# First mixer of block 2: operand in place, inverse between input pieces, group norm by token tile

### What does this kernel compute?

```python
def diff_rwkv_mixer(h, w_in, w_out, ...):
    z = h @ w_in                                  # 1024 x 3328
    za, zb = z[..., :A_COLS], z[..., A_COLS:]
    oa = rms_norm(diff_attention(qa, ka, va, lam), subln) * (1.0 - lam_init)   # 4 heads, 2 maps each
    ob, v_b = rwkv7_time_mix(zb, ...)
    return concatenate([oa, ob], axis=-1) @ w_out, v_b

def rwkv7_time_mix(zb, ...):
    r, k, v, xw, xa, xg = split(token_shift(zb, mu))
    w = -softplus(-(w0 + tanh(xw) @ w_up)) - 0.5;  decay = exp(-exp(w))
    a = sigmoid(a0 + xa @ a_up);  g = sigmoid(xg) @ g_up
    kk = k * k_k;  kk = kk / max(sqrt(sum(kk * kk)), 1e-12)      # by head of 64
    k = k * (1.0 + (a - 1.0) * k_a)
    # per token: S = S * decay - (S kk) (kk * a)^T + v k^T;  y = S r
    y = head_group_norm(rwkv7_recurrence(r, decay, k, v, kk, a), ln_w, ln_b)
    return (y + sum(r * k * r_k) * v) * g, v
```

### What was edited?

The combined operand QR no longer lies over HH/HL: its two halves are the buffers of KK and r, multiplied in place. The input columns are ordered (v of attention, then) low-rank parts, k, r, attention q, attention k, v instead of low-rank, k, r, v, q, k. The weight splits become a strand of their own with fixed turns. The triangles, the inverse, the gates and the bonus are laid out anew in turns, from turn 10 on; attention starts in turn 17 with two PSUM banks for scores instead of three. The group norm runs by token tile, tile 0 inside the chunks; two of the four output products of attention are placed between the last ones of the time mix. MA (attention's high and low parts) lies in the lower ring, so one weight load of the next feed-forward waits for its last reader.

```diff
@@ load of the next feed-forward's weights
+            if (s, blk) == (1, 1):
+                w.wait_ge(E.at("m0_pe", "attention", 1))
@@ class Rwkv
-    COLUMNS = ((1024, 512), (3072, 256), (2048, 512), (1536, 512), (2560, 512), (0, 512), (512, 512))
+    COLUMNS = ((1024, 512), (3072, 256), (2048, 512), (1536, 512), (0, 512), (512, 512), (2560, 512))
-    CHAIN, ATTENTION = 2, 22
+    CHAIN, ATTENTION = 1, 17
+    SPLIT_AT = ((0, 0, ("mix0", 2048)), (2, 3, ("mix0", 1536)), (6, 7, ("mix0", 0)), (12, 13, ("mix0", 512)), (16, 17, ("mix0", 2560)),
+                (20, 21, ("out0", 0)), (25, 26, ("out0", 1)))
-        self.QR = M.at("QR", seam.at_h, (4, 4, 2, 64))
+        self.QR = bufs[:, 0:6:5, :].rearrange("p i (a b) -> p i a b", a=4)
+        self.MA = [L.at("m0_AH", L.top - D, (4, 256), F32R), L.at("m0_AL", at_s2, (4, 256), F32R)]
+    def splits(self, part, e, w):
+        for turn in range(27):
+            for first, second, name in self.SPLIT_AT:
+                for q, at in ((0, first), (1, second)):
+                    if at == turn:
+                        part(e, w, name, (q,))
+            yield
@@ sp
-        w.wait_ge(*S.E.end(*DIF, "dif_const"))
+        w.wait_ge(*S.E.end(*DIF, "dif_const"), S.E.at("rwk_pe", "inv", 2))
@@ pe
-        for half, t in ((0, 0), (1, 0), (0, 1), (1, 1)):
-            self.pe_out(e, w, self.MB, 1, half, t).then_inc(*E.up("m0_pe", "y", t, half))
+        for half in range(2):
+            self.pe_out(e, w, self.MB, 1, half, 0).then_inc(*E.up("m0_pe", "y", 0, half))
+        for half in range(2):
+            self.pe_out(e, w, self.MA, 0, half, 1).then_inc(*E.up("m0_pe", "attention", half))
+        for half in range(2):
+            self.pe_out(e, w, self.MB, 1, half, 1).then_inc(*E.up("m0_pe", "y", 1, half))
@@ pe_rwkv, right after kkr
+        self.product(e, w, "l", ...)
+        yield
+        triangles("gb", self.BT, [E.at(D_, "qr")], 0, 1, 2, 3)
+        yield
+        self.product(e, w, "a2", ...)
+        yield
+        self.product(e, w, "a2t", ...)
...
@@ pe_chunks
+            if c == 2:
+                self.pe_var(e, w, 0)
...
+                if c == 1:
+                    self.pe_mean(e, w, 0)
@@ dve_rwkv
-        w.wait_ge(E.at(A_, "p1"), E.at(A_, "p0"), E.at("used", ("mix0", 512)))
-        for p in range(4):
-            v.tensor_tensor(self.QR[:, p, :, 0, :], c4(self.KK, p), c4(self.P1, p), ALU.mult)
-            ins = v.tensor_tensor(self.QR[:, p, :, 1, :], c4(self.r, p), c4(self.P0, p), ALU.mult)
-        ins.then_inc(*E.up(D_, "qr"))
+        v.tensor_tensor(self.KK, self.KK, self.P1, ALU.mult).then_inc(*E.up(D_, "qr0"))
...
+        v.tensor_tensor(self.r, self.r, self.P0, ALU.mult).then_inc(*E.up(D_, "qr"))
@@ act, the group norm's deviation, now by token tile
+    def act_deviation(self, a, w, t):
+        S, E, sq = self.S, self.S.E, self.tile(self.SQ, t)
         a.preload_act_table_set("natural_log_exp_and_others")
+        w.wait_ge(E.at("rwk_pe", "var", t))
+        a.activation(sq, ..., ACT.Ln, scale=1.0 / 64, bias=S.eps_ln).then_inc(*E.up("rwk_act", "log", t))
+        w.wait_ge(E.at("rwk_act", "log", t))
+        a.activation(sq, sq, ACT.Exp, scale=-0.5).then_inc(*E.up("rwk_act", "dev", t))
```

More of the change, by code:

```diff
@@ L2424, in __init__ @@
         at1 = M.top
-        self.buf = [M.take(f"rw_buf{i}", D) for i in range(6)]
+        bufs = M.take("rw_buf", 6, D)
+        self.buf = [bufs[:, i, :] for i in range(6)]
+        self.QR = bufs[:, 0:6:5, :].rearrange("p i (a b) -> p i a b", a=4)
         at_g = M.top
@@ L2524, in pe_pieces @@
             wh, wl = S.parts.of(name, 8)
-            ps, free = B.take((4, 5) if j is None else (4, 5, 6, 7), ("mix0", c0, q), ("dif_act", "qk", c0, q) if j is None else ("rwk_dve", "zs", j))
+            ps, free = B.take((4, 5) if j is None else (4,) if c0 == 2560 else (4, 5, 6, 7), ("mix0", c0, q), ("dif_act", "qk", c0, q) if j is None else ("rwk_dve", "zs", j))
             c = slice(q * 128, (q + 1) * 128)
-            w.wait_ge(*(E.at(*f) for f in free), S.parts.ready(name))
-            mm3(e, ps[:, 0:256], [(wh[:, k, c], wl[:, k, c], self.HH[:, k, :], self.HL[:, k, :]) for k in range(8)]).then_inc(
-                *E.up("mix0_pe", c0, q))
+            w.wait_ge(*(E.at(*f) for f in free))
+            for part in range(2):
+                w.wait_ge(E.at("split_dve", name, part))
+                ins = mm3(e, ps[:, 0:256], [(wh[:, k, c], wl[:, k, c], self.HH[:, k, :], self.HL[:, k, :]) for k in range(4 * part, 4 * part + 4)],
+                          part == 0, part == 1)
+            ins.then_inc(*E.up("mix0_pe", c0, q))
             if last:
@@ L2539, in pe_dif @@
         S, E, B = self.S, self.S.E, self.S.B
-        three = (4, 5, 6)
+        two = (5, 6)
         U = self.units()
+        yield
         w.wait_ge(E.at("dif_act", "qk", 512, 3))
@@ L2545, in pe_dif @@
                 t, h = U[i - 1]
-                ps, free = B.take(three, ("dif", "pt", t, h), ("dif_act", "pt", t, h))
+                ps, free = B.take(two, ("dif", "pt", t, h), ("dif_act", "pt", t, h))
                 w.wait_ge(*(E.at(*f) for f in free), E.at("dif_dve", "p", t, h))
@@ L2555, in pe_dif @@
                     hp = HALF[mp]
-                    ps, free = B.take(three, ("dif", "s", t, h, mp), ("dif_dve", "s", t, h, mp))
+                    ps, free = B.take(two, ("dif", "s", t, h, mp), ("dif_dve", "s", t, h, mp))
                     w.wait_ge(*(E.at(*f) for f in free))
@@ L2572, in pe_dif @@
         yield
-        S.pe_columns(e, w, "dif_pe", ("oa",), halves(self.OA), 4, three, ("dif_dve", "dif_dve"), E.at("dif_dve", "oa"))
+        S.pe_columns(e, w, "dif_pe", ("oa",), halves(self.OA), 4, two, ("dif_dve", "dif_dve"), E.at("dif_dve", "oa"))
         yield
@@ L2577, in pe_dif @@
             w.wait_ge(*(E.at(*f) for f in B.freed.get(b, ())))
[L2578 to L2581, removed]
+        self.pe_out(e, w, self.MA, 0, 0, 0).then_inc(*E.up("m0_pe"))
+        yield
+        yield
+        self.pe_out(e, w, self.MA, 0, 1, 0).then_inc(*E.up("m0_pe"))
     def each(self, e, out, terms):
@@ L2610, in pe_rwkv, with triangles, gates @@
         D_, A_ = "rwk_dve", "rwk_act"
+        t, AD, both = self.tiles, (A_, D_), lambda key: (lambda c0: [E.at((A_, D_)[c0 // 2], key, c0)])
+        rows = lambda key, src, ready: self.product(e, w, key, (A_, A_), lambda h, c, p: src[h, p, 64 * c:64 * c + 64],
+                                                    lambda h, c, p: S.ident[h, h], lambda c0: [ready])
+        def triangles(key, src, ready, *cs):
+            for c in cs:
+                ps, free = B.take(four, ("rwk", key, c), (D_, key, c))
+                w.wait_ge(*(E.at(*f) for f in free), *ready)
+                self.each(e, ps.rearrange("p (a b) -> p a b", a=4), [
+                    (lambda h, p: src[h, p, 64 * c:64 * c + 64], lambda h, p: self.QR[h, :, p, 64 * c:64 * c + 64])]).then_inc(*E.up("rwk_pe", key, c))
+        def gates(*ps_):
+            for p in ps_:
+                ps, free = B.take(four, ("rwk", "g", p), (D_, "bg", p))
+                w.wait_ge(*(E.at(*f) for f in free), E.at(A_, "xg"))
+                e.matmul(ps[:, 0:256], self.gup[:, p * 128:(p + 1) * 128], self.XG, start=True, stop=True, skip_group_check=True).then_inc(
+                    *E.up("rwk_pe", "g", p))
+        yield
         w.wait_ge(*E.end("rwk_const"))
@@ L2634, in pe_rwkv @@
             for p in range(2):
-                for t in range(2):
-                    q = 8 * t + 2 * (2 * hf + p)
+                for tt in range(2):
+                    q = 8 * tt + 2 * (2 * hf + p)
                     for u in range(2):
-                        ins = e.matmul(ps[HALF[u], 256 * p + 128 * t:256 * p + 128 * t + 128],
+                        ins = e.matmul(ps[HALF[u], 256 * p + 128 * tt:256 * p + 128 * tt + 128],
                                        self.n16[:, q + u:q + u + 1].broadcast_to([128, 64]), S.ident, start=True, stop=True, skip_group_check=True)
@@ L2642, in pe_rwkv @@
         yield
+        self.product(e, w, "l", (D_, D_), lambda h, c, p: self.QR[h, 0, p, 64 * c:64 * c + 64], lambda h, c, p: self.BT[h, p, 64 * c:64 * c + 64],
+                     lambda c0: [E.at(D_, "qr0"), E.at(D_, "bt")])
         yield
+        triangles("gb", self.BT, [E.at(D_, "qr")], 0, 1, 2, 3)
         yield
+        self.product(e, w, "a2", AD, t(self.LdT), t(self.Ld), lambda c0: [E.at(D_, "l", c0), E.at(D_, "lt", c0)])
+        yield
+        self.product(e, w, "a2t", AD, t(self.Ld), t(self.LdT), lambda c0: [])
         for hf in range(2):
-            ps, free = B.take(four, ("rwk", "rk", hf), (D_, "bon", hf))
+            ps, free = B.take(four, ("rwk", "rk", hf), (A_, "rk", hf))
             w.wait_ge(*(E.at(*f) for f in free), E.at(D_, "rk"))
@@ L2649, in pe_rwkv @@
         yield
-        for p in range(4):
[L2651 to L2685, removed]
```

(128 more changed lines are left out.)

159 lines of the change are left out of this document (79 added, 80 removed).

### Where does the old version spend its time?

How to read it: one execution, slowest core, us unless ns; L and a number is a source line. 1 busy time by engine, 2 the same in 40 slices (tenths; PEclk the granted TensorE clock), 3 DMA queues, 4 the chain that set the end, 5 groups by cost and what they waited for, 6 DMA issues and landing times.

```text
span 2567.2 us, 36114 instructions
## 1 busy us (share of the span) xinstructions
PE 2108.1 (82%) x16306; PEld 1509.5 (59%) x16306; DVE 915.5 (36%) x1325; ACT 741.7 (29%) x1125; POOL 104.3 (4%) x140
## 2 busy tenths in 40 slices
PE   4998976666668866666669998888999999999999
PEld 2764642222224522222239987776998998977997
DVE  4655330000002410000035445556445444445533
ACT  3433310000001200000035445335445444454542
POOL 2100000000000000000001100000100100000010
PEclk8999987888789897888879999899999999999999
DMA  8369779999999499999985543223645645543542
GB/s 278 126 221 386 281 334 426 427 427 427 428 428 402 184 428 427 427 428 427 427 301 191 186 153 115 80 68 107 197 181 172 197 181 189 197 157 123 188 159 104
DMA packets 200026, 679.28 MB, mean 265 GB/s; under 512 B 7953, under 2 KB 101297, under 8 KB 175553
## 3 DMA queue, kind: packets, MB, share of 16 engines
q1 hardware_dynamic: 195328, 664.49, 66.5%
q0 software_dynamic: 2496, 7.24, 0.8%
q10 hardware_dynamic: 2048, 5.24, 0.6%
HBM read 675.90 MB, written 1.05 MB: 264 GB/s over the span
## 4 chain that ended last, share of the span: by engine, by line
PE 55%; DMA 34%; DVE 6%; ACT 3%; SPq 1%; issue 1%; DVEq 0%; ACTq 0%
PE ps L253 44%; DMA ring<-in_w_exp_gate 10%; DMA ring<-in_w_exp_down 10%; DMA ring<-in_w_exp_up 9%; DMA ring<-in_w_mod 4%; PE ps L1858 2%; DVE ring_r L679 2%; PE ps L2589 2%; PE ps L1873 1%; PE ps L782 1%; ACT ring_r L670 1%; PE ps L611 1%; DMA ring<-in_ffn_wgu 1%; SPq L698 1%; PE ps L620 1%
## 5 line engine op out<-in xcount | busy, mean ns | idle before, releaser
L253 PE MATMUL ps<-HH,ring_r 128*128 128x256 f32 x2720 | 538.5, 283 | 6.9 <-DVE ring_r L679 4.6
L253 PEld LDWEIGHTS ps<-HH,ring_r 128*128 128x128 f32 x2720 | 437.4, 190 | 10.9 <-DVE ring_r L679 5.7
L1858 PE MATMUL ps<-ring,XS 128*32 128x256 f32 x4096 | 292.9, 437 | 156.5 <-DMA ring<-in_w_exp_gate 107.4
L679 DVE TENSOR_TENSOR ring_r<-ring,ring_r 128x2048 fp32r<-128x2048 f32 (+2 forms) x152 | 325.8, 2185 | 175.2 <-ACT ring_r L670 175.0
L1858 PEld LDWEIGHTS ps<-ring,XS 128*32 128x32 f32 x4096 | 137.1, 122 | 341.0 <-DMA ring<-in_w_exp_gate 162.6
L253 PE MATMUL ps<-HL,ring_r 128*128 128x256 f32 x1136 | 320.1, 282 | 0.0
L670 ACT ACTIVATE ring_r<-ring 128x2048 fp32r<-128x2048 f32 (+2 forms) x152 | 268.6, 1822 | 143.2 <-PE ps L253 91.5
L1873 PE MATMUL ps<-ring,AT 128*32 128x512 f32 x960 | 160.4, 804 | 139.2 <-DMA ring<-in_w_exp_down 136.5
L2082 ACT ACTIVATE SG<-ps 128x256 f32<-128x256 f32 x32 | 12.3, 384 | 818.5 <-PE ps L1858 807.4
L253 PEld LDWEIGHTS ps<-HL,ring_r 128*128 128x128 f32 x1136 | 215.9, 190 | 0.6 <-issue 0.5
L1973 DVE TENSOR_TENSOR AA<-SG,ps 128x256 f32<-128x256 f32 x32 | 13.5, 421 | 515.4 <-PE ps L1858 515.4
(11 more groups left out here) (532 smaller groups left out, 2833.1 us busy)
## 6 DMA issues: line engine op xcount, KB each, us to landing
ring<-in_w_exp_gate SPq DMA_DIRECT2D x64, 2048.0 KB, 36.1
ring<-in_w_exp_up SPq DMA_DIRECT2D x64, 2048.0 KB, 36.1
ring<-in_w_exp_down SPq DMA_DIRECT2D x64, 2048.0 KB, 36.5
ring<-in_ffn_wgu SPq DMA_DIRECT2D x88, 1024.0 KB, 7.7
ring<-in_w_mod SPq DMA_DIRECT2D x24, 2048.0 KB, 13.9
ring<-in_ffn_wd SPq DMA_DIRECT2D x20, 2048.0 KB, 7.8
ring<-in_odd_w_in SPq DMA_DIRECT2D x12, 2048.0 KB, 7.8
ring<-in_even_w_in SPq DMA_DIRECT2D x6, 2048.0 KB, 7.7
```

Source lines behind the costliest of these rows:

```text
L253: ins = e.matmul(out, l, r, start=start and i == 0, stop=stop and i == n - 1, skip_group_check=True)
L679: v.tensor_tensor(lo[:, c], s[:, c], hi[:, c].bitcast(F32), ALU.subtract).then_inc(*E.up("split_dve", name, q))
L1858: ins = e.matmul(self.GU[which][32 * j:32 * j + 32, :], self.XS[:, 4 * hk + k, 32 * n:32 * n + 32], W[:, k, 256 * j:256 * j + 256], start= ...
```

### How long did it take before?

| | us |
|---|---|
| median of 3 runs | 2570.73 |
| the profiled execution, time | 2568.99 |
| its span on the core | 2567.2 |
| TensorE busy (matmul) | 2108.1 |
| VectorE busy | 915.5 |
| ScalarE busy | 741.7 |

### What was expected?

TensorE was taken to bound the stretch, lacking ready work. 20 us of idle time filled, plus 4 for a better clock, minus 2 for table loads and tail, made 22 us faster: 2549 us, range 2537 to 2561.

### What happened to the run time?

The kernel now needs 1.1% less time.

The kernel after the change took 2544.78 us (median of 4 runs, 2540.92 to 2545.83), the one before 2570.93 us on the same chip: a ratio of 0.9891, 95% interval 0.9877 to 0.9905, so 26 us faster.

A forecast was written before the change was run, and what follows sets the result against it.

The forecast's parts named there:

- TensorE bounds the stretch; what it lacks is ready work: First mixer of block 2, 1530 to 1765 us: TensorE idles 40.6 us; half, 20 us, taken as filled.
- A better clock gives back perhaps 4 us.: Same mixer, mean granted clock 0.91 before: a faster clock was to save perhaps 4 us beyond the filled idle time.
- Products stand between pieces, which hide the copies behind each product: Mixer's inverse: eleven of fifteen products between 2.85 us input pieces, hiding copies; part of the 20 us of idle time filled.
- The two gaps of 4.8 and 4.2 us in the preparation: Idle TensorE in the two stretches from 1570 to 1610 us, where the preparation runs beside the input pieces.
- About 6 us of work covers a wait of the same size: Mixer's end: six products after the last variance cover the group norm wait; most of its 9.65 us already in the 20.
- A tail in which recurrence and attention wait for one another: Mutual waiting in the mixer's tail, together with table loads of 1.28 us each: a loss of 2 us.
- The strongest way to the other side: Slow case: turns wait on three chains, a weight load comes late; kernel ends at 2578 us; chance of slower 0.05.
- The late second weight load: Next feed-forward's second weight load, held until attention's output products are done, comes late; part of the 2578 us slow case.
- every turn waits for the slowest of three chains: After the input pieces, attention, recurrence and group norm share each turn; part of the 2578 us slow case.
- 20 given back twice over: The slow case's loss: 20 us given back twice over, said to end the kernel at 2578 us.

### Why was the prediction right in time and wrong in cause?

**The main cause.** The mixer became 29.3 us shorter, and the largest single part is the preparation of the time mix, not the inverse. Four small products on VectorE (kk = k * k_k, later part of the operand QR) stood behind a weight split of 5.4 us, and TensorE waited 4.8 us for their square. Moved ahead of the split, in the kernel before and alone, they shortened the mixer from 229.1 to 219.9 us; moved back in the kernel after, they lengthened it from 199.8 to 210.0 us. Half of that is the wait, the rest mostly slow clock behind it. In medians of the whole time the same two moves show as 7.6 and 5.9 us, less than in the mixer of one profile each.

The other parts, in one order of undoing them: the bonus, gate and value-row products moved out of the input pieces gave 2.8 us more. Group norm by token tile gave 6.3 us (6.7 us with the inverse and attention late: 210.5 against 203.8). The inverse between the pieces together with the early attention gave 4.0 us (203.8 against 199.8). That leaves 29.3 - 9.2 - 2.8 - 6.7 - 4.0 = 6.6 us in the rest (column order, operand in place, the other small operations), which no run takes apart. The traces show two waits of TensorE that are gone with it, without showing what each is worth: 2.9 us on the operand that was written behind the last input piece, and 1.4 of 2.4 us on the low-rank input. Each weight split done in one turn instead of by halves in two showed nothing in the mixer (199.4 against 199.8), though the median time was 4.9 us lower; if anything, the halves don't help.

**"TensorE bounds the stretch; what it lacks is ready work", half of 40.6 us filled.** Right about the amount. Idle time fell by 24.9 us (40.6 to 15.7) where 20 were forecast.

**"A better clock gives back perhaps 4 us."** Right, 4.4 us of busy time for the same 2514 matmuls.

**"Products stand between pieces, which hide the copies behind each product", taken as the source of the 20 us.** Wrong, and this is the step that failed. With the inverse alone put back behind the pieces the mixer took 202.7 us, 2.9 more than after the change. The early inverse does bring the chunks forward, by 17.5 us, but then they share their turns with attention: 43.7 us instead of 30.2. Gain in one stretch was counted without asking what the next would wait for. The two gaps of 4.8 and 4.2 us in the preparation were read from the right rows and given to the wrong cure: their releasers are kk's square and the bonus operand. With the inverse, and the bonus with it, put back behind the pieces neither wait returned, so it was not the inverse that filled them.

**"About 6 us of work covers a wait of the same size" at the end.** Right in mechanism and size: with the group norm of both tiles put back behind the last chunk the mixer took 206.1 us, 6.3 more, and TensorE waited 6.0 us on it. It was counted inside the 20 us, so it didn't add.

**"A tail in which recurrence and attention wait for one another", with table loads: 2 us.** The mechanism was right and the size was off. The chunks' part takes 13.5 us more than with attention out of the way (43.7 against 30.2). The table loads are small: the profile has 8 in the mixer after against 7 before, 1.28 us each. The Trainium skill, "ScalarE: Activation LUTs", section "What ACT_TABLE_LOAD costs", gives the same 1283 ns and adds a drain of about 1380 ns to every switch. The trace of the kernel after doesn't show the drain: a load at 1552.23 us is followed by its operation at 1553.53 and the next load at 1553.96, 1.30 us for a switch.

**The strongest way to the other side** had two parts. The late second weight load for the next feed-forward didn't come: from the mixer's end to the feed-forward's first product it is 16.4 us after (1744.2 to 1760.6) and 16.5 us before (1768.2 to 1784.7), and from there to the end of the span the two kernels take the same time: 799.0 us from the mixer's end in both. That every turn waits for the slowest of three chains did come, in the 13.5 us above, and was outweighed. Its price of 2578 us doesn't follow from its words: 2549 us with 20 given back twice over is 2589.

The time, 2549 us forecast and 2544.78 measured, was near because idle TensorE was priced as a whole, and the change cured it in more places than the one that was argued. For the 20 us that is luck: the mechanism named for them is worth a few.

### What carries over to other kernels?

Before a gap is counted as something that new work will fill, follow its releaser back: here four operations of 0.27 us behind a split (5.4 us in the kernel before, 3.1 us of one in the kernel after with kk put back) cost 9 to 10 us of the mixer, and moving them was worth more than the rebuilt inverse. Price work that is moved forward by what ends last afterwards, and undo each part alone as well as together: a late attention cost 14.3 us with the inverse early, and only 1.1 us (203.8 against 202.7) with it late. Prefer the length of the changed stretch to the total when a part elsewhere moves by several us from run to run: the mixer began anywhere from 1536.8 to 1545.4 us, with no operation changed ahead of it. Take more than one profile where effects of 1 us matter.

### What did the hardware show beyond that?

A gap can cost more than its length. With kk put back behind the split in the kernel after, this is seen at one place. After 5.4 us without a matmul, 16 small matmuls took 3.57 us instead of 1.68, a factor of 2.1, and the mean granted clock of the next 10 us was 0.62, as in this row of windows (after the times: busy us and instructions of TensorE's matmuls, its weight loads, VectorE, ScalarE and GpSimd, then the granted clock, DMA share and GB/s):

```profile
1567.90:1577.90 10.00, 10.00 (x57) 10.00 (x58) 3.94 (x8) 4.69 (x5) 0.00 (x0) 0.62 0.01 2
```

The Trainium skill, "TensorE: Matmul & The Clock Gate", section "Part 1: The HAM clock gate", has the clock at 1.2 GHz after idleness and 2.4 GHz when busy; the factor of 2.1 is close to the factor of 2 between these levels. A busy TensorE in such a row is no sign of health: it is "10.00 of 10.00" with 57 matmuls, where the kernel after, in the same work (1568.98 to 1578.98 us), has 101 in 10.00 us at 1.00.
